# The attention's output weights asked for four rows before the end of the first retrieval

## What was changed

SyncE waits for 124 added rows, not 128, before it asks for `D_WO` and `D_WO + 1`. The wait for all 128 is moved ahead of `D_Q1`, the third chunk of the list.

```diff
             sp.wait_ge(sem("q_mm"), PH)
             sp.wait_ge(sem("score_mm"), PH)
-            sp.wait_ge(sem("row_added0"), TOPK * PH)
+            sp.wait_ge(sem("row_added0"), TOPK * PH - 4)
             for i in (D_WO, D_WO + 1, D_Q1, D_Q1 + 1, D_Q1 + 3, D_Q1 + 2):
                 dst, loaded, _n = direct_place(i)
-                if i == D_Q1 + 3:
+                if i == D_Q1:
+                    sp.wait_ge(sem("row_added0"), TOPK * PH)
+                elif i == D_Q1 + 3:
                     sp.wait_ge(sem("q_proj"), 2)
                 elif i == D_Q1 + 2:
                     sp.wait_ge(sem("kv_mm"), 4)
                 sp.dma_start(dst[:, :], stream[NSPLIT + i]).then_inc(loaded, 16)
```

## The program it belongs to

```python
for i in range(DEPTH):                      # DEPTH = 2
    h = rmsnorm(x, mix_norm_g[i])
    if i % 2 == 0:
        x = x + chunk_gmlp(h, ...)
    else:
        x = x + window_sink_attention(h, ...)   # ends in: out @ w_o + b_o, w_o is 1024 x 1024
    h = rmsnorm(x, ffn_norm_g[i])
    x = x + peer_layer(h, ...)

def peer_layer(h, w_query, keys_1, keys_2, expert_u, expert_v):
    q = h @ w_query                         # 1024 x 2048
    # 8 heads: top 16 of 128 x 128 product keys -> idx, gate
    a = gelu(einsum('td,thkd->thk', h, expert_u[idx])) * gate
    return einsum('thk,thkd->td', a, expert_v[idx])
```

## The kernel as it stood

| | before |
|---|---|
| device time, median of 3 runs | 864.22 us (863.32 to 879.76) |
| device time of the profiled execution | 864.03 us |
| its span, slowest core | 862.3 us (the cores: 852.4 to 862.3) |
| PE busy | 556.2 us (65%) |
| DVE busy | 492.3 us (57%) |
| POOL busy | 429.7 us (50%) |
| ACT busy | 220.7 us (26%) |
| DMA, mean rate | 314 GB/s, 270.64 MB |
| chain that ended last | DMA 58%, PE 16%, DVE 8%, POOL 7%, issue 7% |

### One profiled run, no edit

The page is one execution under the profiler, slowest core; times in us unless marked ns, Lnnn a source line. Parts: engine busy times, 40 slices in busy tenths (PEclk is TensorE's granted clock), DMA queues, the critical chain, the costliest instruction groups (busy, mean ns, idle before and its releaser), DMA issues.

```text
span 862.3 us, 8317 instructions; the slowest of 8 cores (852.4 to 862.3 us)
## 1 busy us (share of the span) xinstructions
PE 556.2 (65%) x2846; PEld 220.8 (26%) x2855; DVE 492.3 (57%) x1107; ACT 220.7 (26%) x463; POOL 429.7 (50%) x447
## 2 busy tenths in 40 slices
PE   4999999955774344443343388878675555656556
PEld 1456975432321010100000033312442100101101
DVE  4865999476687676867774510200358456564440
ACT  4654974232211201120220042220331110212100
POOL 6207700075686555655665655553017755635552
PEclk9899999888686555555555579997996655555657
DMA  9999889999999999999999999997999999999996
GB/s 275 332 332 323 271 289 325 331 318 292 333 330 320 322 331 319 327 322 322 326 330 330 326 322 325 305 305 231 300 330 317 330 320 323 329 318 327 321 301 222
DMA packets 62229, 270.64 MB, mean 314 GB/s; under 512 B 7364, under 2 KB 7748, under 8 KB 58348
## 3 DMA queue, kind: packets, MB, share of 16 engines
q0 software_dynamic: 55824, 202.76, 72.7%
q1 hardware_dynamic: 6364, 67.36, 24.0%
HBM read 269.83 MB, written 0.26 MB: 313 GB/s over the span
## 4 chain that ended last, share of the span: by engine, by line
DMA 58%; PE 16%; DVE 8%; POOL 7%; issue 7%; ACT 2%; SPq 0%; POOLq 0%; DVEq 0%; ACTq 0%
DMA arena<-in_u_table,arena 38%; DMA raw<-in_v_table,arena 11%; DMA arena<-in_v_table,arena 6%; PE mid L1213 3%; POOL arena L486 3%; DVE arena L1028 3%; PE acc L1438 3%; DMA wide<-in_rows 2%; DMA raw<-in_stream 2%; POOL arena L498 2%; PE pair L1227 2%; PE bank L1245 2%; POOL raw L498 2%; DVE wsp L762 2%; PE acc L1280 1%
## 5 line engine op out<-in xcount | busy, mean ns | idle before, releaser
L486 POOL DMA_INDIRECT arena<-in_u_table,arena x192 | 187.8, 978 | 267.5 <-DVE arena L972 118.4
L1438 PE MATMUL acc<-raw,arena 128*64 128x512 f32 x424 | 161.6, 859 | 122.0 <-DMA raw<-in_v_table,arena 112.8
L1028 DVE SCALAR_TENSOR_TENSOR arena<-arena,mid 128x1024 f32<-128x1024 f32 x128 | 156.1, 1219 | 122.9 <-DMA arena<-in_u_table,arena 122.2
L1438 PE MATMUL acc<-arena 128*64 128x512 f32 x344 | 137.7, 889 | 109.8 <-DMA arena<-in_v_table,arena 107.4
L498 POOL DMA_INDIRECT raw<-in_v_table,arena x106 | 102.5, 967 | 64.1 <-issue 22.0
L695 ACT ACTIVATE arena<-arena 128x4 f32<-128x4 f32 x48 | 9.9, 205 | 401.1 <-DVE arena L1028 401.1
L498 POOL DMA_INDIRECT arena<-in_v_table,arena x86 | 82.4, 958 | 43.1 <-issue 19.4
L762 DVE TENSOR_TENSOR wsp<-raw,wsp 128x2048 bf16<-128x2048 f32 x36 | 85.1, 2398 | 20.7 <-ACT wsp L529 20.6
L1438 PEld LDWEIGHTS acc<-raw,arena 128*64 128x64 f32 x424 | 32.9, 175 | 243.3 <-issue 198.2
L1028 DVE SCALAR_TENSOR_TENSOR arena<-arena,pair 128x1024 f32<-128x1024 f32 x48 | 58.5, 1219 | 36.8 <-DMA arena<-in_u_table,arena 36.1
L1438 PEld LDWEIGHTS acc<-arena 128*64 128x64 f32 x344 | 26.5, 179 | 206.4 <-issue 191.6
(11 more groups left out here) (273 smaller groups left out, 618.0 us busy)
## 6 DMA issues: line engine op xcount, KB each, us to landing
raw<-in_stream SPq DMA_DIRECT2D x25, 2048.0 KB, 17.2
wsp<-in_stream SPq DMA_DIRECT2D x5, 2048.0 KB, 21.1
arena<-in_u_table,arena POOLq DMA_INDIRECT x192, 17.5
raw<-in_stream SPq DMA_DIRECT2D x4, 512.0 KB, 11.1
raw<-in_v_table,arena POOLq DMA_INDIRECT x106, 17.0
arena<-in_v_table,arena POOLq DMA_INDIRECT x86, 16.0
xres<-in_x_main SPq DMA_DIRECT2D x1, 512.0 KB, 5.6
arena<-in_mix_main POOLq DMA_DIRECT2D x1, 512.0 KB, 13.9
```

Of the source, the lines that this page charges most:

```text
L486: pool.indirect_dma_start(u_rows[g % U_RING], None, u_tables[layer], bass.IndirectOffsetOnAxis(ap=expert[:, r, k:k + 1], axis=0)) \
L1028: nc.vector.scalar_tensor_tensor(u_rows[g % U_RING], u_rows[g % U_RING], 1.0, x_, ALU.mult, ALU.mult, accum_out=dots[:, r, k:k + 1]).then_ ...
L1438: mm = nc.tensor.matmul(acc_[OWN * half:OWN * half + OWN, :], diag[v % DIAGS], v_row(layer, v)[:, 512 * half:512 * half + 512], start=laye ...
```

## Forecast, written ahead of the run

Around the change the core was taken to wait for transfers, and the tail to be bound by them. Gains of 1.8 + 0.4 = 2.2 us gave 864.2 - 2.2 = 862.0 us, range 859.3 to 864.9.

## Timing with the edit

The edit cost 0.75% of the run time.

The kernel became slower: 869.54 us median (868.39 to 881.38, 7 runs) against 864.43 us before (7 runs), a ratio of 1.0075 with a 95% interval of 1.0047 to 1.0103. (Ratios compare fast runs alone, so they are not the quotients of the medians, which here would be 1.0059.) The profiled execution took 881.38 us: its cores 1 to 3 came to the 124th row 3 to 8 us later than before, by something earlier that the spans of the other runs do not show. It came to the 124th row within 0.5 us of where it did before and spans 868.5 us, against 861.9 us before.

The account below looks back on a forecast made before the run.

Parts of the forecast that it names:

- the request moves ahead by the last four rows, 3.8 us: End of row adding: two 2 MB weight requests go out earlier by four of 128 rows, at most 4.2 us, taken as 3.8.
- the last gathers have nearly landed: End of row adding: request at about 598.3 us, weights flowing from about 600, chunks landing near 616.2.
- its wait of up to 1.8 us: Output projection: it waited only 1.8 us for the weights, so 1.8 of the 3.8 us reach it.
- what lies behind it to gain: Later queries and second retrieval's gathers: four query chunks come up to 3.8 us earlier, giving another 0.4 us.
- The hole of 600 to 604 us: Before the output weights: DMA engines moved 3 GB/s, then 307; filling this hole is what the transfers have to gain.
- the tail to pass a shift on: Tail of the kernel: bound by transfers, it passes the 1.8 + 0.4 = 2.2 us gain on.
- a rival that the weights take rate from the last gathers: End of row adding: weights take half the gathers' rate, last row 1 to 2 us later, 865.5 us; no own chance given.

## Review

### Why the prediction was wrong

It said 862.0 us (859.3 to 864.9), 2.2 us faster, and the kernel took 869.54 against 864.43 us, slower by a ratio of 1.0075.

- The step that failed: the request moves ahead by the last four rows, 3.8 us, and by the time the weights flow the last gathers have nearly landed, so the rows end when they did. It was read from core 6 of the trace before, whose TensorE was behind at half clock, so that its gathers had landed ahead of its rows, and its last four rows took 3.9 us. On the other seven cores they took 5.0 to 6.9 us, most rows released by a gather just landed: at the request the gathers for the last rows are in flight on nearly every core. The request puts 4 MB beside them. On core 5, in 7 us, the weights took 62% of the engines' time and the gathers 40% (before 96%), 0.79 MB instead of 2.40 MB. The last four rows took 9.0 us instead of 5.7 on the mean of the cores.
- **The main cause** of the loss is this: the early weights pass through the same 16 engines as the last gathers, each last row waits for its gather, and so the last four rows take 3.3 us longer on the mean. The gathers in flight matter: asked for only one row ahead, when they had landed, the weights cost nothing (1.0005 of before). The bytes asked for matter little: with one of the two chunks ahead the kernel took 1.0063, and the rows were as late as with two (9.4 us for four). How the weights are cut into packets matters, 16.4 KB each against 4.1 KB for a gather. With all 4 MB asked for four rows ahead in 2 KB packets the kernel took 1.0016; with 0.5 MB ahead in 2 KB packets 1.0019, with 0.5 MB ahead in 16 KB packets, as full rows of 16 partitions, 1.0095. Two things stay open: the 4 MB in 2 KB packets were also asked for more slowly, in 16 requests, and the full rows also wrote to few partitions, each packet taking 1.5 us on core 5 instead of 0.8. The gathers moved 0.12 MB per us beside the large packets and 0.15 beside the small ones, from 1.6 us after the request to the last row, over all cores. The Trainium skill, page "DMA: Bandwidth & Descriptors", section "Queues, rings and completion order", says that each engine takes turns between its queue rows a whole packet at a time. The trace agrees in direction, 1.46 MB of weights against 0.79 MB of gathers, but not packet for packet as the profile counts them (89 against 226), and no run shows that the page's packet is the profile's.
- TensorE's clock was not in the sum at all. TensorE, waiting in each of the late rows (1.08 us of work in 2.2 to 3.1), fell from a granted clock of 1.00 to 0.50, and the stretch from the last row to the output projection took 18.6 to 19.9 us on seven cores. On a core with neither a low clock nor a wait for weights it took 16.3. The mean over the cores was 18.9 us, before 17.2, so 1.7 us net; the wait for the weights, which is gone, is counted in before's. The last row too is longer at the low clock, 1.98 instead of 1.08 us on core 5, so that a part of the 3.3 us belongs to the clock. With four filling matmuls in the waits the rows were as late as ever, the clock stayed up on five of eight cores, and these took 16.3 to 16.8 us; the ratio of that kernel was 1.0039 (1.0013 to 1.0065), not clearly apart from 1.0075 (1.0047 to 1.0103). The Trainium skill, page "TensorE: Matmul & The Clock Gate", section "Part 1: The HAM clock gate", has the throttled clock as the default, which activity releases. The traces agree in part: with filling matmuls in the waits core 5 stayed at 1.00, three cores did not.
- The two terms, 3.3 and 1.7 us, make 5.0 of the 5.1 us by which the medians differ, and some of that closeness is luck: the trace they come from is the disturbed one. A second trace of the change has 2.2 and 0.7 us in its means; that execution took 2.6 us over before's median, but the median of its kernel was 8.1 us over.
- The projection was to lose its wait of up to 1.8 us, and what lies behind it to gain. The wait did vanish (1.3 us on core 5 before, none after), and on core 0, whose rows were not late, the way from the last row to the first gather of the second retrieval fell from 39.1 to 37.8 us. On core 5 the projection still came 6.8 us later, because the last row and the slow stretch came first.
- The hole of 600 to 604 us was to be filled, and the tail to pass a shift on. The hole was filled, and on core 5 the tail passed the shift on, but a late one. What the prediction read wrongly is what an earlier stream is worth. From the last row to the first gather it is 38.7 us on the mean before, 37.8 of them without any wait for weights, and the 12.6 MB of the six chunks at about 320 GB/s take 39 us: in the kernel before the two end together. A stream that starts earlier ends earlier, and the engines run dry in front of the second retrieval, for about 12 us on core 5. Only what shortens the way to the first index can shorten the kernel, and here it grew.
- The prediction had a rival that the weights take rate from the last gathers, 865.5 us. It had the right mechanism, and its size, 1 to 2 us, was too small: the four rows alone lost 3.3 us, and the clock was missing from it.

### What to carry to other kernels

A hole in the transfers is worth something only if what it fills is what the next stage waits for; else the hole moves behind the stream. Before a bulk load is asked for earlier, look on every core, not on one, whether small transfers on the critical path are still in flight at that moment, and compare the packets of the two queues. If the load has to be early, try it in packets no larger than those it runs beside; here that took most of the loss away (1.0016 instead of 1.0075) and gained nothing over before. Count also what a stall of a few microseconds does to TensorE's clock in the stretch behind it.

### What was not expected of the hardware

- Half a megabyte, asked for as full rows of 16 partitions (32 packets of 16.4 KB), held the last gathers up longer (12.4 us for four rows) than 4 MB over all partitions (7.9 and 9.0 us), with the engines 0.09 busy on the mean near the end. Why those few packets cost so much is open.
- On core 5 the 4 MB in packets of 2 KB let 2.45 MB of weights and gathers pass in 7 us, in packets of 16 KB 2.24 MB. Over all cores, from 1.6 us after the request to the last row, it was the other way: 0.28 MB per us with the small packets, 0.33 and 0.35 with the large. Whether small packets cost rate is not settled here.
- One f32 matmul of 128x64 by 128x512 alone takes two records of 0.43 us at a granted clock of 1.00, 0.86 us. A row's two, each on its own half of the output partitions, together take hardly more: on core 6 before, where no gather was awaited, 20 records ran in 4.46 us, 0.89 us a row.
